# Expert weights split two chunks ahead, and three row loads moved to the Pool queue

## The diff under test

Splits run two chunks ahead (`AHEAD = 2`): two chunks are loaded and split before the loop, and step c splits chunk c+2, so that chunks 0 and 1 of the next item are split ahead of the output copies. The numbers of raw and split buffers stay. The transposes of the next item's tokens, and the copies after them, come one and two steps earlier. The transfers of `gate`, `norm` and `x2` are issued by GpSimd instead of SyncE, once 8 splits are done, and ahead of its loop.

```diff
@@ -1873,15 +1873,15 @@
 
 
 
-    RAW, SPLIT = 4, 3
+    RAW, SPLIT, AHEAD = 4, 3, 2
     HF = D // 4
     with ExitStack() as ctx:
         def sb(name, shape, dt=F32):
             return ctx.enter_context(nc.sbuf_tensor("e_" + name, shape, dt))
 
         s = sems(ctx, nc, "e", "w0 w1 w2 w3 idx idx_seen hi lo used xt x_hi x_lo th sg hid hid_t ht_hi ht_lo y_a y_v "
-                 "y_out end gate_in norm_in x_in",
-                 d["program"], "ident_in xg")
+                 "y_out end",
+                 d["program"], "ident_in xg gate_in norm_in x_in")
         landed = (s["w0"], s["w1"], s["w2"], s["w3"])
         w_raw = sb("w_raw", [P, RAW, WCOLS])
         w_hi, w_lo = sb("w_hi", [P, SPLIT, WCOLS], F32R), sb("w_lo", [P, SPLIT, WCOLS], F32R)
@@ -1919,26 +1919,24 @@
 
         @block.sync
         def _(sp):
+            def load(expert, c):
+                return sp.dma_start(w_raw[:, c % RAW, :], d["w_experts"][bass.ds(expert * ECH + c, 1)
+                                    ].rearrange("a p n -> (a p) n")).then_inc(landed[c % RAW], 16)
+
             first = sp.value_load(items[0:1, 1:2], min_val=0, max_val=EXPERTS - 1)
-            sp.dma_start(w_raw[:, 0, :], d["w_experts"][bass.ds(first * ECH, 1)].rearrange("a p n -> (a p) n")
-                         ).then_inc(landed[0], 16)
-            sp.dma_start(gate[:], d["mod_rows"][0:1, 3, :].to_broadcast([P, D])).then_inc(s["gate_in"], 16)
-            sp.dma_start(norm[:], d["final_norm_w"].to_broadcast([P, D])).then_inc(s["norm_in"], 16)
-            sp.dma_start(x2[:], d["x2"].rearrange("(t p) n -> p t n", p=P)).then_inc(s["x_in"], 16)
+            for c in range(AHEAD):
+                load(first, c)
             n_items = count(sp)
             with sp.Fori(0, n_items) as i:
                 here = sp.value_load(items[0:1, bass.ds(i + 1, 1)], min_val=0, max_val=EXPERTS - 1)
-                for c in range(1, ECH):
+                for c in range(AHEAD, ECH):
 
                     sp.wait_ge(s["lo"], i * ECH + (c + 1))
-                    sp.dma_start(w_raw[:, c % RAW, :], d["w_experts"][bass.ds(here * ECH + c, 1)
-                                 ].rearrange("a p n -> (a p) n")).then_inc(landed[c % RAW], 16)
+                    load(here, c)
                 after = sp.value_load(items[0:1, bass.ds(i + 2, 1)], min_val=0, max_val=EXPERTS - 1)
-                sp.wait_ge(s["lo"], i * ECH + (ECH + 1))
-                sp.dma_start(w_raw[:, 0, :], d["w_experts"][bass.ds(after * ECH, 1)].rearrange("a p n -> (a p) n")
-                             ).then_inc(landed[0], 16)
-            for loaded in (s["gate_in"], s["norm_in"], s["x_in"]):
-                sp.wait_ge(loaded, 16)
+                for c in range(AHEAD):
+                    sp.wait_ge(s["lo"], i * ECH + (c + ECH + 1))
+                    load(after, c)
 
         @block.gpsimd
         def _(pool):
@@ -1947,6 +1945,10 @@
             pool.wait_ge(s["idx"], 1)
             pool.indirect_dma_start(x_rows[:], None, d["h2"], bass.IndirectOffsetOnAxis(ap=idx[:], axis=0)
                                     ).then_inc(s["xg"], 16)
+            pool.wait_ge(s["lo"], RAW + 8)
+            pool.dma_start(gate[:], d["mod_rows"][0:1, 3, :].to_broadcast([P, D])).then_inc(s["gate_in"], 16)
+            pool.dma_start(norm[:], d["final_norm_w"].to_broadcast([P, D])).then_inc(s["norm_in"], 16)
+            pool.dma_start(x2[:], d["x2"].rearrange("(t p) n -> p t n", p=P)).then_inc(s["x_in"], 16)
             n_items = count(pool)
             with pool.Fori(0, n_items) as i:
 
@@ -1959,6 +1961,8 @@
                 pool.wait_ge(s["ident_in"], 16)
                 pool.indirect_dma_start(x_rows[:], None, d["h2"], bass.IndirectOffsetOnAxis(ap=idx[:], axis=0)
                                         ).then_inc(s["xg"], 16)
+            for loaded in (s["gate_in"], s["norm_in"], s["x_in"]):
+                pool.wait_ge(loaded, 16)
 
         @block.scalar
         def _(act):
@@ -1966,13 +1970,16 @@
                 act.wait_ge(s["xt"], before + g + 1)
                 act.activation(x_part(x_hi, g), x_bank(g)[:], ACT.Copy).then_inc(s["x_hi"], 1)
 
-            hi(act, 0, 16, None)
+            for c in range(2):
+                hi(act, c, 16, None)
             for g in range(4):
                 x_group(g, 0)
+            for c in range(2, AHEAD):
+                hi(act, c, 16, None)
             n_items = count(act)
             with act.Fori(0, n_items) as i:
                 for c in range(ECH):
-                    nxt = c + 1
+                    nxt = c + AHEAD
                     hi(act, nxt % ECH, i * (16 * ECH // RAW) + 16 * (nxt // RAW + 1), i * ECH + (nxt + 1))
                     if c in (4, 12):
 
@@ -1984,8 +1991,8 @@
                         half = c // 19
                         act.wait_ge(s["hid_t"], i * 2 + (half + 1))
                         act.activation(x_part(hid_hi, half), banks[2 * half][:], ACT.Copy).then_inc(s["ht_hi"], 1)
-                    if c >= 20:
-                        x_group(c - 20, i * 4 + 4)
+                    if 18 <= c < 22:
+                        x_group(c - 18, i * 4 + 4)
 
                 act.wait_ge(s["used"], i * ECH + (ECH + SPLIT))
                 act.wait_ge(s["y_out"], i * 16)
@@ -2006,13 +2013,16 @@
 
 
             dve.sem_inc(s["lo"], RAW)
-            lo(dve, 0, 1)
+            for c in range(2):
+                lo(dve, c, c + 1)
             for g in range(4):
                 x_group(g, 0)
+            for c in range(2, AHEAD):
+                lo(dve, c, c + 1)
             n_items = count(dve)
             with dve.Fori(0, n_items) as i:
                 for c in range(ECH):
-                    nxt = c + 1
+                    nxt = c + AHEAD
                     lo(dve, nxt % ECH, i * ECH + (nxt + 1))
                     if c in (5, 13):
 
@@ -2085,10 +2095,10 @@
                             ins = pe.transpose(banks[2 * half][:, kk * P:(kk + 1) * P], hid[:, half, kk * P:(kk + 1) * P],
                                                ident[:])
                         ins.then_inc(s["hid_t"], 1)
-                    if 18 <= c < 22:
-                        if c == 18:
+                    if 17 <= c < 21:
+                        if c == 17:
                             pe.wait_ge(s["xg"], i * 16 + 32)
-                        x_group(c - 18, i * 4 + 4)
+                        x_group(c - 17, i * 4 + 4)
 
 
 def combine_and_final_norm(nc, d, pair_w, places, x2, gate, norm):
```

## What the kernel has to compute

```python
def moe(h, w_router, router_bias, w_gate, w_up, w_down):
    ...
    order = jnp.argsort(flat_e)
    tok = order // TOP_K
    group_sizes = jnp.bincount(flat_e, length=N_EXPERTS).astype(jnp.int32)
    xs = x[tok]
    hid = jax.nn.silu(lax.ragged_dot(xs, w_gate, group_sizes)) * lax.ragged_dot(xs, w_up, group_sizes)
    ys = lax.ragged_dot(hid, w_down, group_sizes) * gate_w.reshape(-1)[order][:, None].astype(x.dtype)
    out = jnp.zeros_like(x).at[tok].add(ys)
    return out.reshape(bsz, seq, d)

def reference(...):
    ...
        h2 = rmsnorm(x, norm2_w[l]) * (1.0 + sc2) + sh2
        x = x + g2 * moe(h2, w_router, router_bias, w_gate[l], w_up[l], w_down[l])
    return rmsnorm(x, final_norm_w)
```

## The kernel as it stood

| what | value |
|---|---|
| median of 3 runs | 3629.18 us (3627.50 to 3629.93) |
| span of the profiled execution | 3625.4 us |
| TensorE busy | 3011.2 us, 83% |
| VectorE busy | 2262.7 us, 62% |
| ScalarE busy | 1467.4 us, 40% |
| high-part copies (ScalarE, line 1907) | 433 of 1917 ns |
| low-part subtractions (VectorE, line 1911) | 433 of 2289 ns |
| expert weight loads | 433 of 1 MB, 6.4 us from issue to landing |
| output copies of one item to the next | 75.06 us (first 2281.7, last 3557.7) |

### Its profile

How to read it: one execution, slowest core, us unless ns; L and a number is a source line. 1 busy time by engine, 2 the same in 40 slices (tenths; PEclk the granted TensorE clock), 3 DMA queues, 4 the chain that set the end, 5 groups by cost and what they waited for, 6 DMA issues and landing times. The chain is left out here.

```text
span 3625.4 us, 40168 instructions
## 1 busy us (share of the span) xinstructions
PE 3011.2 (83%) x14164; PEld 2496.9 (69%) x14164; DVE 2262.7 (62%) x1972; ACT 1467.4 (40%) x1322; POOL 297.6 (8%) x257
## 2 busy tenths in 40 slices
PE   1289999999999917855989946999999999999992
PEld 0278878878878817743867745777777777777771
DVE  5654554554554577734432255878887888878886
ACT  1132232232232211122211114666666666666663
POOL 0000100100100132301000010000000000000003
PEclk7599999999999955567999967999999999999996
DMA  7534344334334341243754129999999999999995
GB/s 301 186 116 165 124 158 168 124 154 173 124 154 173 124 69 44 48 186 132 240 207 155 58 94 352 371 363 361 366 363 365 359 363 365 367 361 360 363 363 206
DMA packets 149619, 827.24 MB, mean 228 GB/s; under 512 B 33282, under 2 KB 41858, under 8 KB 56514
## 3 DMA queue, kind: packets, MB, share of 16 engines
q1 hardware_dynamic: 128452, 718.56, 53.3%
q0 software_dynamic: 14176, 72.41, 5.1%
q10 hardware_dynamic: 6944, 35.65, 2.7%
HBM read 752.11 MB, written 74.44 MB: 228 GB/s over the span
## 5 line engine op out<-in xcount | busy, mean ns | idle before, releaser
L1911 DVE TENSOR_TENSOR e_w_lo<-e_w_raw,e_w_hi 128x2048 fp32r<-128x2048 f32 x433 | 986.0, 2289 | 259.3 <-ACT e_w_hi L1907 258.2
L1907 ACT ACTIVATE e_w_hi<-e_w_raw 128x2048 fp32r<-128x2048 f32 x433 | 827.3, 1917 | 394.6 <-PE e_ps L63 242.1
L61 PE MATMUL e_ps<-e_w_hi,e_x_hi 128*128 128x512 f32 x1152 | 471.2, 409 | 80.2 <-DVE e_w_lo L1911 78.7
L61 PE MATMUL g_proj<-h_hi,g_w_hi 128*128 128x512 f32 x1168 | 484.3, 415 | 38.6 <-DVE g_w_lo L491 37.8
L63 PE MATMUL e_ps<-e_w_hi,e_x_lo 128*128 128x512 f32 x1152 | 465.4, 404 | 0.0
L62 PE MATMUL e_ps<-e_w_lo,e_x_hi 128*128 128x512 f32 x1152 | 465.3, 404 | 0.0
L63 PE MATMUL g_proj<-h_hi,g_w_lo 128*128 128x512 f32 x1168 | 462.8, 396 | 0.0
L62 PE MATMUL g_proj<-h_lo,g_w_hi 128*128 128x512 f32 x1168 | 461.3, 395 | 0.0
L491 DVE TENSOR_TENSOR g_w_lo<-g_w_raw,g_w_hi 128x1024 fp32r<-128x1024 f32 x148 | 184.5, 1248 | 223.5 <-ACT g_w_hi L353 223.2
L61 PEld LDWEIGHTS e_ps<-e_w_hi,e_x_hi 128*128 128x128 f32 x1152 | 228.0, 198 | 136.2 <-DVE e_w_lo L1911 86.3
L61 PEld LDWEIGHTS g_proj<-h_hi,g_w_hi 128*128 128x128 f32 x1168 | 223.4, 191 | 80.4 <-issue 30.0
(11 more groups left out here) (420 smaller groups left out, 4316.5 us busy)
## 6 DMA issues: line engine op xcount, KB each, us to landing
e_w_raw<-in_w_experts_dram SPq DMA_DIRECT2D x433, 1024.0 KB, 6.4
g_w_raw<-in_w_in_dram SPq DMA_DIRECT2D x75, 1024.0 KB, 6.8
g_ada_w<-in_w_mod_dram SPq DMA_DIRECT2D x64, 1024.0 KB, 4.8
a_w<-in_w_ada_dram SPq DMA_DIRECT2D x32, 1024.0 KB, 4.8
y_moe<-e_y ACTq DMA_DIRECT2D x18, 1024.0 KB, 8.5
p_w_raw<-in_w_proj_dram SPq DMA_DIRECT2D x16, 1024.0 KB, 6.7
y_moe<-p_zeros ACTq DMA_DIRECT2D x16, 1024.0 KB, 5.7
o_w_raw<-in_w_out_dram SPq DMA_DIRECT2D x16, 1024.0 KB, 4.8
```

The lines of the kernel that those rows point to most:

```text
L61: pe.matmul(out, w_hi, a_hi, start=start, stop=False)
L1907: act.activation(w_hi[:, c % SPLIT, :], w_raw[:, c % RAW, :], ACT.Copy).then_inc(s["hi"], 1)
L1911: dve.tensor_tensor(w_lo[:, c % SPLIT, :], w_raw[:, c % RAW, :], w_hi[:, c % SPLIT, :].bitcast(F32), ALU.subtract).then_inc(s["lo"], 1)
```

## Timing with the edit

About level: a run takes 0.41% more time than it did.

The changed kernel takes 3646.89 us (median of 20 runs, 3625.25 to 3657.95) against 3629.91 us (20 runs) of the kernel before beside it: a ratio of 1.0041, 95% interval 1.003 to 1.0052. It is slower by about 15 to 17 us. The profiled execution's span is 3646.9 us.

What follows compares the result with a forecast made beforehand. TensorE was taken to bound the expert stage, through one stall per item. Item boundaries (+5 us), start (+3), end (1.5 to 2 later) and perhaps late weight loads summed to about +11 us: 3640 us, range 3594 to 3656.

Steps and rivals of the forecast that it cites:

- The stop at chunk 20: Expert stage, chunk 20: hidden activations' remainder now stands behind split 21, ending 4.85 us after its start; 1.5 us lost per item.
- The stop at the item's end: TensorE's wait at each item's end: shrinks from 4.06 us to about 2.8 us, winning 1.2 us per item.
- The clock behind that stop: TensorE after the item-end stop: clock still falls to 1.2 GHz, so twelve matmuls take 5.2 us, not 2.6 to 2.7.
- Late weights: Expert weight loads: late ones may add a little; no size given.
- The cost of an item: Net over 17 item boundaries: +0.3 us each, +5 us in all.
- The start: Start of expert stage: the 10 us stop goes, but 6 MB of rows return behind chunk 8 at some 400 GB/s: +3 us.
- The end: End of the kernel: 1.5 to 2 us later.
- The way to the other side: Clock stays up after the 2.8 us stop: each boundary gives back 2.5 us, 42 in all, about 3600 us; faster 0.38.

## Review

### Why the prediction of 3640 us came near, and which of its steps failed

The forecast was 3640 us, about 11 us slower; 3647 us was measured, 0.41% (0.3 to 0.52%) slower. The direction was right and the time near. That the time came so near is in part luck: one step was wrong and one term far too small, by 1.7 and 1.8 us an item in opposite directions.

The main cause of the measured outcome is the order of work on ScalarE and VectorE. With splits two chunks ahead an item wins 2.90 us at its end, and loses more than that elsewhere. Some 1.7 us are lost at chunk 20: the low part of the hidden activations, which chunk 20 needs, stands behind the low part of chunk 21, and TensorE waits for it 1.5 us in each item (25.1 us over 17). Another 1.8 us are lost to expert weights that land late, which they do only under the new order. With the order alone changed and the row loads left on SyncE the kernel is 0.46% slower, so the order is enough for the whole loss. With the high and low part of the hidden activations put one step earlier, ahead of split 21, the changed kernel goes from 0.41% slower to 0.52% faster than before (3617.98 us against 3638.50 in one job). The stop at chunk 20 is gone there, and the waits for late work at chunks 9 and 17 are smaller too (3.40 and 3.60 us a chunk instead of 3.83 and 3.86), so the two losses are linked and don't simply add up.

Step by step:

- The stop at the item's end. It was to shrink from 4.06 us to about 2.8, because the second split goes ahead of the output copies but delays them by 1.5 us; it measured 2.69 us, with VectorE's copies 1.36 us late. Right. (The forecast set 8.15 us until the third chunk is ready beside 6.65 us; the 6.65 us before the change are the second chunk's.)
- The clock behind that stop. It was to fall each time, as before the change, so that only 1.2 us were won. This step was wrong. After the same 2.69 us TensorE went on at full clock in 7 of 17 items, and in the other 10 it issued 5 to 8 matmuls at the half clock instead of mostly 11. All in all the 17 items have 87 matmuls spaced about 0.43 us where they had 179, at 0.2 us each some 18 us. With the shorter stop the item's end won 2.90 us, not 1.2.
- The stop at chunk 20. It was to be new and to cost 1.5 us. The mean stop is 1.48 us, and chunk 19's time, stop included, rose by 1.71 us. Right.
- Late weights. They were said to "add a little", with no number of their own; the sum leaves about 1 us for them in the whole kernel. This term was mis-sized: halving the bytes of each weight load took the changed kernel's items from 75.6 us to 73.8, and the kernel before's from 75.06 to 75.08, in one execution of each. So late weights cost 1.8 us an item, 30 us in all, and only under the new order. Without them the items would have been 1.2 us faster than before. Some 1.1 us of it sits where TensorE's transposes wait for the hidden product, which VectorE makes (chunks 9 and 17), which now also stands behind one more low part and so is late whenever a chunk lands late.
- The cost of an item was forecast at +0.3 us and is +0.57 us: 1.7 us more were won at the end than forecast, 1.8 us more lost to late weights and 0.2 us more at chunk 20.
- The start was to cost 3 us, as the stop of 9.6 us at the second chunk goes but the 6 MB of rows come back later. In the traces it costs 6.3 us with the whole change and 5.7 us with the rows alone moved. With the whole change the DMA engines are busy 68% and 76% of two windows in which they were fully busy before, and the time is missing when rows and weights share them: from 2240 to 2250 us TensorE issued 24 matmuls instead of 47. Timed, however, the kernel with the rows alone moved is only 1.7 us slower, with an interval from 2 us faster to 5 us slower, and the order without the move is no faster than the whole change. So the size of this term stays open.
- The end was to be 1.5 to 2 us later; it measured 0.6 us.

The way to the other side that the forecast named, 3600 us if the clock stays up, came half true in its condition and not in its time: the clock did stay up in part, and the late weights took it back.

What stays open: why the weights come late. The bytes are the same, and the DMA engines' busy share was 0.96 in both kernels, at 363 and 361 GB/s; but with the hidden split one step earlier they moved 374 GB/s at 0.97. A likely reason is that a raw buffer is loaded again only when its low part is made, and each stop holds the low parts, and so the loads, back. That wasn't isolated.

The Trainium skill, "DMA: Bandwidth & Descriptors", section "Issuing engines are not separate DMA queues", says that transfers issued by ScalarE, SyncE or GpSimd run on the same 16 DMA engines and interleave. The traces agree: with the rows on the Pool queue, TensorE went on only every 5.0 to 6.2 us to a next chunk (2.7 us is its own need) while those rows moved, at 419 to 427 GB/s in all.

### What to carry to other kernels

Splitting further ahead with the same buffers doesn't make a split earlier where that split still waits for its buffer; it only changes what stands in front of what in each engine's order. So for each piece of small work between the splits, count from the release that starts the split ahead of it to the moment its reader arrives: here the low part was ready 4.84 us after that release, and TensorE was free for it after 3.6. And where less idle time of the bottleneck engine is left, look for late data at the work with the least slack: here late weights took back 1.8 of the 2.90 us won in each item.

### What the runs showed of the hardware

- The half clock behind a stop isn't a matter of the stop's length alone: after stops of 4.06 to 4.14 us it was met 17 times in 17, after stops of 2.68 to 2.77 us 10 times in 17. The stop that shrank by 1.4 us won 2.9 us. With halved weight loads, when little else varies, an item that kept the full clock took 72.8 to 72.9 us and one that lost it 74.4 to 74.5: 1.5 us for one spell of the half clock.
- At the two clock levels, 2.4 and 1.2 GHz, the matmuls with 512 columns started every 0.227 us and every 0.427 us. The Trainium skill, "TensorE: Matmul & The Clock Gate", section "Wait — 56ns, not 53.3ns?", gives 215.7 and 426.7 ns for back-to-back matmuls of 512 columns; the half clock agrees, and at full clock this kernel's, each with a weight load of its own, are 11 ns further apart.
- The list of waits doesn't hold all that an item loses: TensorE's waits over 17 items went up by 18.1 us, while the gaps between matmul starts, beyond the two paces above, went up by about 28 us. That is what a time some 10 us longer asks for, when the half clock costs some 18 us less.
- The point at which this stage starts, behind 2.2 ms of code that no kernel here touches, differed by 20 us (2182 to 2202 us) between profiled executions. Parts of a stage have to be compared from its own start.
